# X by rows turned on TensorE from x by features instead of loaded from DRAM

**Profile.** How to read it: one execution, slowest core, us unless ns; L and a number is a source line. 1 busy time by engine, 2 the same in 40 slices (tenths; PEclk the granted TensorE clock), 3 DMA queues, 4 the chain that set the end, 5 groups by cost and what they waited for, 6 DMA issues and landing times.

```text
span 773.0 us, 10762 instructions; the slowest of 8 cores (761.5 to 773.0 us)
## 1 busy us (share of the span) xinstructions
PE 684.2 (89%) x3716; PEld 487.1 (63%) x3716; DVE 611.9 (79%) x889; ACT 489.0 (63%) x628; POOL 48.7 (6%) x42
## 2 busy tenths in 40 slices
PE   4689999999989999999999999888999867877776
PEld 4668867888755778867577996455654433333454
DVE  4548678687977886989968538889999978888985
ACT  4435586446765555766647436666979767878672
POOL 0000002100000420000400002100000000000000
PEclk9897999999998999999979999988999999999887
DMA  8999889989899998999997799999999999999990
GB/s 271 332 256 336 276 268 320 326 262 309 264 327 329 310 296 271 293 340 320 329 316 253 230 332 336 308 322 319 334 316 336 331 325 334 333 320 342 322 338 33
DMA packets 64312, 234.20 MB, mean 303 GB/s; under 512 B 7275, under 2 KB 7787, under 8 KB 63851
## 3 DMA queue, kind: packets, MB, share of 16 engines
q1 hardware_dynamic: 64115, 233.18, 93.6%
q10 hardware_dynamic: 144, 0.34, 0.2%
HBM read 228.42 MB, written 5.08 MB: 302 GB/s over the span
## 4 chain that ended last, share of the span: by engine, by line
PE 53%; DMA 25%; DVE 10%; issue 6%; ACT 2%; POOL 1%; SPq 1%; DVEq 0%; POOLq 0%; ACTq 0%
PE product L892 13%; DMA w_raw<-w 13%; PE product L883 12%; DVE w_lo L541 7%; PE keys L986 5%; DMA w_raw_weighted<-w 5%; DMA w_raw_rows<-w 5%; PE keys L930 3%; PE keys L931 3%; PE keys L936 3%; DMA w_raw_rotated<-w 3%; ACT w_hi L429 2%; PE turned L957 2%; PE turned L950 1%; PE product L1006 1%
## 5 line engine op out<-in xcount | busy, mean ns | idle before, releaser
L541 DVE TENSOR_TENSOR w_lo<-w_raw,w_hi 128x1024 fp32r<-128x1024 f32 x278 | 330.5, 1219 | 64.2 <-ACT w_hi L429 56.7
L429 ACT CAST w_hi<-w_raw 128x1024 fp32r<-128x1024 f32 x278 | 284.2, 1050 | 115.0 <-DMA w_raw<-w 56.0
L892 PE MATMUL product<-w_lo,x_own_split 128*84 128x512 f32 x448 | 151.3, 420 | 23.6 <-DVE w_lo L541 22.0
L883 PE MATMUL product<-w_hi,x_own_split 128*84 128x512 f32 x448 | 148.0, 412 | 6.3 <-ACT w_hi L429 4.6
L892 PEld LDWEIGHTS product<-w_lo,x_own_split 128*84 128x84 f32 x448 | 61.4, 156 | 93.3 <-DVE w_lo L541 73.7
L883 PEld LDWEIGHTS product<-w_hi,x_own_split 128*84 128x84 f32 x448 | 66.2, 157 | 39.9 <-ACT w_hi L429 8.0
L541 DVE TENSOR_TENSOR w_lo<-w_raw_rows,w_hi 128x1024 fp32r<-128x1024 f32 x66 | 79.6, 1220 | 14.6 <-ACT w_hi L429 12.3
L930 PE MATMUL keys<-x_keys_hi,w_hi 128*128 128x280 f32 x256 | 72.2, 309 | 16.9 <-ACT w_hi L429 11.1
L429 ACT CAST w_hi<-w_raw_rows 128x1024 fp32r<-128x1024 f32 x66 | 68.0, 1046 | 22.6 <-DMA w_raw_rows<-w 22.6
L403 POOL TENSOR_TENSOR rstd<-var_eps,minus_half 42x1 f32<-42x1 f32 (+1 forms) x10 | 33.0, 3303 | 632.5 <-DVE var_eps L655 359.1
L931 PE MATMUL keys<-x_keys_lo,w_hi 128*128 128x280 f32 x256 | 71.1, 304 | 0.0
(11 more groups left out here) (130 smaller groups left out, 803.4 us busy)
## 6 DMA issues: line engine op xcount, KB each, us to landing
w_raw<-w SPq DMA_DIRECT2D x278, 512.0 KB, 11.4
w_raw_rows<-w SPq DMA_DIRECT2D x66, 512.0 KB, 18.8
w_raw_keys<-w SPq DMA_DIRECT2D x34, 512.0 KB, 11.4
w_raw_weighted<-w SPq DMA_DIRECT2D x27, 512.0 KB, 18.9
w_raw_rotated<-w SPq DMA_DIRECT2D x11, 512.0 KB, 18.6
state<-s_in SPq DMA_DIRECT2D x8, 512.0 KB, 9.5
s_out<-state SPq DMA_DIRECT2D x8, 512.0 KB, 11.8
x_keys_raw<-xk SPq DMA_DIRECT2D x4, 560.0 KB, 10.6
```

The source lines that it names most:

```text
L429: act.copy(w_hi[:, q % SPL, :], w_raw(q)).then_inc(w_h, 1)
L541: TT(w_lo[:, q % SPL, :], w_raw(q), f(w_hi[:, q % SPL, :]), ALU.subtract).then_inc(w_l, 1)
L883: x = mm(out, rows_of(k0 + k), wh[:, k, :], start=(k0 + k == 0), stop=False)
L892: x = mm(out, rows_of(k0 + k), wl[:, k, :], start=False, stop=(k0 + k == KPC * GROUP_CHUNKS[kind] - 1))
```

**Timings so far.**

| | before |
|---|---|
| time, median of three (us) | 774.59 (773.47 to 775.46) |
| profiled execution (us) | 775.2 |
| its span, slowest core (us) | 773.0 |
| busy TensorE / VectorE / ScalarE (us) | 684.2 / 611.9 / 489.0 |
| weight queue q1, share of 16 DMA engines | 93.6% |
| bytes moved, mean rate | 234.20 MB, 303 GB/s |
| busy TensorE / ScalarE in 0 to 60 us | 39.55 / 25.95 us |
| copy of a product from PSUM, 84x512, ScalarE (L442) | 582 ns, mean of 56 |

**Reference program.**

```python
def retention_chunk(q, k, v, S):
    scores = jnp.einsum('bhld,bhmd->bhlm', q, k) * dmask
    out = (jnp.einsum('bhlm,bhmv->bhlv', scores, v)
           + jnp.einsum('bhld,bhdv->bhlv', q, S) * q_decay[:, :, None])
    S_new = S * s_decay[:, None, None] + jnp.einsum('bhmd,bhmv->bhdv', k * k_decay[:, :, None], v)
    return out, S_new

def retention_layer(h, pos, w_in, w_out, state):
    proj = h @ w_in
    q, k, v, g = jnp.split(proj, [RET_QK, 2 * RET_QK, 2 * RET_QK + RET_V], axis=-1)
    ...                      # heads, rotary(q), rotary(k), retention_chunk
    yn = ((yf - mu) * lax.rsqrt(var + GN_EPS)).astype(h.dtype)
    return (jax.nn.silu(g) * yn) @ w_out, S_new
```

**Change tried.** X by rows is no longer an input. For each of chunks 2 to 7 TensorE makes two of twelve groups of four transposes from `x_keys_raw`, through two banks `keys`; ScalarE copies each group into `x_by_rows` two chunks later. The raw slot in the place of `x_keys_raw` opens six chunks later, and waits for the turns too. Three rounds have another order of chunks.

```diff
@@ -64,10 +64,10 @@
 
 
 ROUND_ORDER = (
-    "KKKQQKQQGKKGsGGwGwGGwGwVVVVVVVV",
-    "QQKKQQKGsGGwGOOKOwOwGKGGGOOOOwVVVVVVVV",
+    "KKQQKKQQGKKGsGGwGwGGwGwVVVVVVVV",
+    "QQKKQQKGsGGwGOKOOwOwGKGGGOOOOwVVVVVVVV",
     "QQQKQOKsOGGGwGwOwOKOOKGGGGOOwVVVKVVVVV",
-    "QQQQGGsGGGwGGGOwOwOwOVVVVVVVVOOOOOOOOOOOO",
+    "QQQQGGsGGOwOGGGwGwOwOVVVVVVVVOOOOOOOOOOOO",
 )
 GROUP_CHUNKS = {"K": 2, "Q": 4, "G": 4, "V": 4, "O": PAIR, "C": 4, "E": 4}
 STREAM, S_AT, W_AT = [], [], []
@@ -112,6 +112,7 @@
 GATE_AT = {END[m] + 4: m for m in G_MOVING}
 
 
+TURN_ROWS_AT = {n: (2 * (n - 2), 2 * (n - 2) + 1) for n in range(2, 2 + 2 * len(KEYS))}
 CONV_STEPS = ("sum", "silu", "u", "taps", "gated", "hi", "lo")
 
 
@@ -132,7 +133,7 @@
 
 
 RAW_KEYS, RAW_ROWS, RAW_ROTATED, RAW_WEIGHTED = 1, len(KEYS) * D // PART, 1, 3
-KEYS_GONE, ROWS_GONE, WEIGHTED_GONE = (PARTS * n_ for n_ in (K_END[0] + 6, W_AT[-1] + 3, V_END[-1] + 11))
+KEYS_GONE, ROWS_GONE, WEIGHTED_GONE = (PARTS * n_ for n_ in (K_END[0] + 12, W_AT[-1] + 3, V_END[-1] + 11))
 MORE = {KEYS_GONE: RAW_KEYS, ROWS_GONE: RAW_ROWS + RAW_ROTATED, WEIGHTED_GONE: RAW_WEIGHTED}
 SLOT, ring_, SLOTS = [], list(range(RAW)), RAW
 for q_ in range(PARTS * CHUNKS):
@@ -170,7 +171,7 @@
         return 1
 
 
-def hybrid_step(nc, w, xk, x_rows, xq_in, consts, s_in, y_t, s_own, s_out, cs_out):
+def hybrid_step(nc, w, xk, xq_in, consts, s_in, y_t, s_own, s_out, cs_out):
     ctx = ExitStack()
     with ctx:
         def sb(name, shape, dt=F32, at=ctx):
@@ -285,7 +286,7 @@
             return k_bank[0] if hd % PAIR and b == 0 else p_bank[V_MOVING[hd] % 2]
 
 
-        con_in, xq_in_s, xn_in = sem("constants_in"), sem("x_own_in"), sem("x_rows_in")
+        con_in, xq_in_s, xn_done, xn_set = sem("constants_in"), sem("x_own_in"), sem("x_rows_turned"), sem("x_rows_set")
         xk_in = [sem(f"x_keys_in{c}") for c in range(4)]
         w_in = [sem(f"w_in{s}") for s in range(SLOTS)]
         s_ld = [sem(f"state_in{s}") for s in range(2)]
@@ -341,6 +342,7 @@
                     elif q >= KEYS_GONE:
 
                         sp.wait_ge(xk_l, 4)
+                        sp.wait_ge(xn_done, 4 * len(KEYS))
                     sp.dma_start(w_raw(q), w[q]).then_inc(w_in[SLOT[q]], 16)
 
             for n in range(CHUNKS):
@@ -348,9 +350,6 @@
                 load_chunk(n)
                 if n == 1:
                     sp.dma_start(con[:, :], consts).then_inc(con_in, 16)
-                if n == 7:
-                    for t, (k0, rows) in enumerate(KEYS):
-                        sp.dma_start(x_n[0:rows, t, :], x_rows[k0:k0 + rows, :]).then_inc(xn_in, 16)
                 hd = ended(V_END, n, -6)
                 if hd is not None:
                     if hd >= 2:
@@ -499,6 +498,12 @@
                     act.wait_ge(a_done, 4 * r + b + 1)
                     act.copy(a_v[:, 4 * b:4 * b + 4, :, 0:NQ],
                              k_bank[b % 2][:, 0:4 * W2].rearrange("p (k e n) -> p k e n", k=4, e=PAIR)).then_inc(a_hi, 1)
+                if n - 2 in TURN_ROWS_AT:
+                    for g in TURN_ROWS_AT[n - 2]:
+                        c, t = divmod(g, len(KEYS))
+                        rows = KEYS[t][1]
+                        act.wait_ge(xn_done, g + 1)
+                        act.copy(x_n[0:rows, t, KPC * P * c:KPC * P * c + KPC * P], k_bank[g % 2][0:rows, :]).then_inc(xn_set, 1)
                 r = ended(S_AT, n, 6)
                 if r is not None:
 
@@ -971,8 +976,19 @@
                             x = mm(out, k_t[:, e, d, k0:k0 + rows], q_t[:, e, d, :], start=(d == 0), stop=(d == DKB - 1))
                 x.then_inc(sc_done, 1)
 
+            def turn_rows(g):
+
+                c, t = divmod(g, len(KEYS))
+                k0, rows = KEYS[t]
+                pe.wait_ge(con_in, 16)
+                if g >= 2:
+                    pe.wait_ge(xn_set, g - 1)
+                for k in range(KPC):
+                    x = pe.transpose(k_bank[g % 2][0:rows, P * k:P * k + P], xk_raw[:, c, k, k0:k0 + rows], ident)
+                x.then_inc(xn_done, 1)
+
             def weighted_inputs(r, b):
-                pe.wait_ge(xn_in, 16 * len(KEYS))
+                pe.wait_ge(xn_set, 4 * len(KEYS))
                 pe.wait_ge(sc_m, 2 * (r + 1))
                 if b >= 2:
 
@@ -1082,6 +1098,9 @@
                     if MOVING[c][0] == "V":
                         for d in range(DKB if MOVING[c][1] % PAIR else 1):
                             state_update(MOVING[c][1], d, c)
+                if n in TURN_ROWS_AT:
+                    for g in TURN_ROWS_AT[n]:
+                        turn_rows(g)
                 r = ended(S_AT, n, 0)
                 if r is not None:
                     scores(r)
@@ -1211,7 +1230,6 @@
         ins = {
             "w": np.concatenate([chunk(cols[kind, i], j) for kind, i, j in STREAM], 0),
             "xk": features(rows).reshape(P, 4, KPC, NK).transpose(1, 0, 2, 3),
-            "x_rows": rows,
             "xq_in": features(np.concatenate([prompt[q0:q0 + NP_], sample], 0)),
             "consts": con,
             "s_in": A(state_ret)[0, core][heads].reshape(HEADS, DKB, P, DV).transpose(0, 2, 1, 3),
```

**Outcome.** The kernel now needs 1.1% less time.

The changed kernel takes 0.9892 of the time before (95% interval 0.9856 to 0.9927), so 8.4 us of the 775.02 us that the kernel before took beside it: some 766.6 us, 1.1% faster. The median of all its executions, 783.03 us, holds many in which one die ran at a lower clock than the other; the ratio leaves those out and rests on two. Measured once more on another chip, the ratio was 0.9918 (0.9891 to 0.9945), 6.4 us. The profiled execution took 768.11 us, its span is 766.0 us, against 775.2 and 773.0 us before.

A forecast was written before the change was run, and what follows sets the result against it. Loading was taken to bound the kernel up to about 57 us, with TensorE nearly full after 60 us and DMA late. Gain 8 to 9 us less 1 to 2 us, about 7 us, gives 767.5 us, range 761 to 774 us.

The forecast's parts named there:

- The place of the gain: Up to about 57 us the kernel is bound by loading, with one wait of 23.43 us for a weight tile.
- The load's price: Three transfers, 2.29 MB, taken out of the start: 7.7 us at 299 GB/s, 10 us at 229 GB/s.
- the low rate in the profile: Between 40 and 52 us, DMA engines fully busy, only 245 and 214 GB/s arrive.
- Most of this hides: In the first 60 us, 6.7 us TensorE and 7.0 us ScalarE turn work mostly hides in over 20 us idle each.
- a bank that ScalarE empties: Turns need a bank emptied only after ScalarE splits the next chunk; TensorE lags some 2 to 3 us for a while.
- Little of the new order: Little was expected of the new chunk order and the later slot; no size given.
- The strongest way to the other side: Turns at 34 to 52 us: 6.7 us exposed, some 4 us waits against 8 gained, about 777 us; slower 0.11.

**Why the prediction was right in the time and wrong in three of its steps.**

The prediction was 767.5 us, faster by about 7 us, because a load of 2.29 MB leaves a start that is bound by loading. The kernel became faster by 8.4 us (ratio 0.9892, 0.9856 to 0.9927), and by 6.4 us (0.9918) on another chip. The main cause is that load: the changed kernel with the load put back beside the turns took 1.0010 of the time before, with the load put back and no turns 0.9995. But the load alone is not the whole cause: with turns instead of the load and the old order of chunks the kernel took 0.9956 of the time before, and 0.9962 on the other chip, 3.0 to 3.4 us. About half of the gain comes only when the order changes too.

- **The place of the gain was right.** Every engine waited for weights that queued behind X by rows. At the first scores, in the median of the cores, the changed kernel is 8.8 us ahead (72.3 against 81.0 us), and at the last scores, some 310 us later, 9.8 us.
- **The load's price was too low for the start.** The prediction took 8 to 9 us, from bytes over rate. Without turns in either kernel, taking the load out moved the first scores by 13.2 us, from 79.7 to 66.6 us. The bytes at 331 GB/s are 6.9 us. The transfers of 96 and 88 partitions also moved slowly: over 30 to 66 us core 1 received 848 x 12 us = 10.18 MB with the load and 992 x 12 us = 11.90 MB without (848 and 992 are the sums of the rates in three stretches of 12 us, in GB/s), and 1.72 MB at 331 GB/s are another 5.2 us. That makes 12.1 of the 13.2 us; the rest is not accounted for. With the same bytes loaded as 128 partitions by 1,024 numbers the rate in 42 to 54 us was 331 instead of 199 GB/s, and the time 0.9922 of before instead of 0.9995. At the end of the kernel the price is nearer the prediction's: 0.9995 less 0.9875 is 9.3 us. The prediction saw the low rate in the profile and used it as one end of a range, but did not ask whether it belonged to the load. The Trainium skill, in "DMA: Bandwidth & Descriptors", section "Rules for kernel authors", advises 128 partitions and at least 1 MiB in one transfer. The low rate of the transfers of 96 and 88 partitions agrees with the first, while transfers of 512 KB came at 331 GB/s here.
- **"Most of this hides" was wrong.** The turns were to hide in the 20 us for which TensorE was idle in the first 60. By stretches that idle time lay elsewhere, as the slowest core of the kernel before shows (a row gives its length, then TensorE's busy time first):

```profile
0.00:20.00 20.00, 9.43 (x51) 9.46 (x52) 9.69 (x13) 9.52 (x9) 0.67 (x6) 1.00 0.89 274
20.00:40.00 20.00, 14.16 (x92) 13.93 (x91) 10.85 (x12) 7.54 (x10) 0.00 (x0) 0.83 1.00 330
40.00:60.00 20.00, 15.96 (x89) 12.19 (x89) 9.62 (x12) 8.89 (x11) 0.00 (x0) 0.94 1.02 267
```

TensorE was idle for 10.6 us before 20 us, 5.8 us from 20 to 40, as long as its wait for the key banks on that core (5.8 us, see the next point), and only 4.0 us from 40 to 60, while the turns run from 30 to 56 us. And those 4.0 us were the load's own: with neither load nor turns TensorE of core 1 is busy for 11.51 and 12.00 us of 12 in the stretches from 42 to 66 us, with the load put back for 7.57 and 5.33. So the turns (0.87 to 1.10 us for two groups in the chain of waits) add 5.7 us at the first scores, about their whole length; 2.0 us of it can be the one wait on core 1 for a bank that ScalarE empties, for which the prediction gave 2 to 3 us. Beside the load they add 1.2 us, no more than the 1.3 us by which the first scores differ in three kernels with the same work up to there. The old profile's idle time was counted where no turns run, and what was left was spent twice, once as gain and once as hiding place. At the end the turns show less: the median core, over the executions that the ratios rest on, took 758.0 us without and 761.7 us with them, 3.7 us, in separate measurements at like clocks, and the two ratios, 0.9875 and 0.9892, differ by 1.3 us with intervals that overlap. So the cost of the turns is shown at the first scores, and its size at the end is not.
- **"Little of the new order" was wrong.** Beside the load the order and the later slot together are worth nothing (0.9995). Beside the turns the order is worth 3.4 us: on one chip 0.9918 with it and 0.9962 without. With three key chunks in a row TensorE waits 6.7 us for ScalarE to empty the key banks; with two Q chunks between it does not. In the kernel before this wait was there as well, 7.4 us, but the load's pause came later on the same path and swallowed it. The later slot was never tried apart.
- **The granted clock was left out, and moved with the load.** With the load, and no turns, TensorE of core 1 did nothing from 50 to 58 us, and its clock was 0.50 from 58 to 66 us, which is the lower of its two levels, 1.2 GHz; without the load it was 1.00 from 42 to 66 us, with turns or not. That 0.50 agrees with the idle level, 4/8 of the pulses or 1.2 GHz, that the Trainium skill gives in "TensorE: Matmul & The Clock Gate", section "Part 1: The HAM clock gate". What the low clock cost by itself no run shows.

So the sum came out near partly by luck, because at the first scores two errors met: a load of 13.2 us priced at 8 to 9, and turns of 5.7 us priced at 1 to 2; 13.2 less 5.7 is 7.5, the order and the later slot beside the load add 1.3 at that place (81.0 to 79.7), together 8.8 us. The two steps are not independent, though. Counted the other way round, turns put in beside the load and the load taken out last, they are 1.2 and 8.7 us (80.9 to 72.25), which are the prediction's sizes. What it missed either way is that the turns come onto the path as soon as the load is gone, and that without the new order the gain would have been about half. The strongest way to the other side, turns exposed where TensorE is full, did come true in its first half. It did not turn the time, since at the start the load cost more than the prediction gave it and the order took away another wait.

What stays open: of the 9.8 us at the last scores the median core keeps 6.4 at the end of the profiled executions (768.8 against 762.4 us). In 550 to 720 us both kernels load at 327 to 331 GB/s with a DMA share of 1.00, so the tail goes at the pace of loading in both; where the 3 us went was not isolated.

**What to carry to other kernels.**

Before a wait is called a gain and idle time a hiding place, ask whether both are the same time: when the transfer that makes the wait goes, work that was to hide in it stands on the path. Ask as well whether the idle time lies where that work will run. A transfer ahead of a busy queue is priced by what the weights behind it lose, which is bytes over rate only if its form moves at the queue's rate; read the rate while it passes, against the rate before it. An order of work that changes nothing while a longer wait lies behind it can be worth microseconds once that wait is gone, so it should be tested together with the change.

**What was not expected of the hardware.**

A load of three transfers of 96 or 88 partitions by 8 KB held the DMA engines at a share of 1.02 while only 199 GB/s came over 12 us; five transfers of 128 partitions with the same bytes gave 331. The slow stretch held the other traffic back as well: the weights' packets of 4,096 B took 335 ns (median) beside that load and 159 ns beside the five transfers. By the Trainium skill, "DMA: Bandwidth & Descriptors", section "Why a DMA increments its semaphore by 16 and not by 1", a transfer goes over the largest number of engines up to 16 that divides both its outer sizes, which by that rule would be 11 for 88 rows and 16 for 96. No run here shows the engines apart, but the low rate does not wait for the 88 rows: it was 217 GB/s from 42 to 46 us, and by 46 us only 127 of the 280 packets of X by rows had begun, fewer than the 192 of the two transfers of 96 rows.
